# Routed expert rows moved by indirect DMA a job ahead, with early splits and packed weights

**Profiler page.** How to read it: one execution, slowest core, us unless ns; L and a number is a source line. 1 busy time by engine, 2 the same in 40 slices (tenths; PEclk the granted TensorE clock), 3 DMA queues, 4 the chain that set the end, 5 groups by cost and what they waited for, 6 DMA issues and landing times.

```text
span 2017.4 us, 26784 instructions
## 1 busy us (share of the span) xinstructions
PE 1883.5 (93%) x10184; PEld 1597.8 (79%) x10184; DVE 1460.1 (72%) x1386; ACT 1143.1 (57%) x994; POOL 460.3 (23%) x149
## 2 busy tenths in 40 slices
PE   7778978999877898899999999999999999999999
PEld 6667878999876787788787787887878878778787
DVE  5966463462297646688787887879878878788787
ACT  4233534434424244477676776767767767677675
POOL 5644455778565355000000000000000000000000
PEclk9878989999988798899999999999999999999999
DMA  6332333555433232699898998998989989899895
GB/s 178 103 105 76 113 105 125 168 167 178 138 103 107 81 106 93 231 367 364 288 367 306 360 365 289 372 333 323 364 292 370 364 285 376 300 356 365 294 364 187
DMA packets 256823, 495.74 MB, mean 246 GB/s; under 512 B 11882, under 2 KB 85866, under 8 KB 256762
## 3 DMA queue, kind: packets, MB, share of 16 engines
q1 hardware_dynamic: 256762, 494.88, 69.6%
HBM read 493.80 MB, written 1.05 MB: 245 GB/s over the span
## 4 chain that ended last, share of the span: by engine, by line
PE 74%; DVE 14%; ACT 5%; issue 5%; POOL 0%; DVEq 0%; ACTq 0%
PE bank L979 49%; PE bank L707 16%; DVE cy L1306 4%; PE bank L929 3%; ACT w_hi L1194 2%; PE bank L1024 1%; DVE qkT L1364 1%; DVE rstd L1362 1%; ACT w_hi L1065 1%; DVE hacc L1579 1%; DVE w_lo L1588 1%; PE bank L830 1%; PE bank L840 1%; PE bank L722 1%; DVE gates L1441 1%
## 5 line engine op out<-in xcount | busy, mean ns | idle before, releaser
L1588 DVE TENSOR_TENSOR w_lo<-raw,w_hi 128x2048 fp32r<-128x2048 f32 x378 | 862.6, 2289 | 184.8 <-ACT w_hi L1194 183.9
L1194 ACT ACTIVATE w_hi<-raw 128x2048 fp32r<-128x2048 f32 x378 | 723.6, 1917 | 241.7 <-PE bank L979 241.6
L630 POOL TENSOR_TENSOR w_lo<-raw,w_hi 128x2048 fp32r<-128x2048 f32 x91 | 429.1, 4726 | 327.9 <-ACT w_hi L1065 327.9
L979 PE MATMUL bank<-w_hi,xg_hi 128*128 128x512 f32 x1008 | 403.3, 400 | 14.6 <-DVE w_lo L1588 7.7
L979 PE MATMUL bank<-w_hi,xg_lo 128*128 128x512 f32 x1008 | 400.4, 397 | 0.0
L707 PE MATMUL bank<-hn_hi,w_hi 128*128 128x272 f32 (+1 forms) x1152 | 356.4, 309 | 44.3 <-POOL w_lo L630 17.9
L707 PE MATMUL bank<-hn_hi,w_lo 128*128 128x272 f32 (+1 forms) x1152 | 344.3, 299 | 0.0
L707 PE MATMUL bank<-hn_lo,w_hi 128*128 128x272 f32 (+1 forms) x1152 | 344.1, 299 | 0.0
L979 PE MATMUL bank<-w_lo,xg_hi 128*128 128x512 f32 x1008 | 276.2, 396 | 0.0
L707 PEld LDWEIGHTS bank<-hn_hi,w_hi 128*128 128x128 f32 x1152 | 231.2, 201 | 56.5 <-issue 21.5
L979 PEld LDWEIGHTS bank<-w_hi,xg_hi 128*128 128x128 f32 x1008 | 189.8, 188 | 60.9 <-DVE w_lo L1588 11.6
(11 more groups left out here) (264 smaller groups left out, 1831.6 us busy)
## 6 DMA issues: line engine op xcount, KB each, us to landing
raw<-in_w_e_gate SPq DMA_DIRECT2D x126, 1024.0 KB, 6.1
raw<-in_w_e_up SPq DMA_DIRECT2D x126, 1024.0 KB, 6.3
raw<-in_w_e_down SPq DMA_DIRECT2D x126, 1024.0 KB, 5.9
raw<-in_w_in SPq DMA_DIRECT2D x42, 1024.0 KB, 5.2
raw<-in_w_ff_gate SPq DMA_DIRECT2D x11, 1024.0 KB, 5.4
raw<-in_w_ff_up SPq DMA_DIRECT2D x11, 1024.0 KB, 5.3
raw<-in_w_ff_down SPq DMA_DIRECT2D x10, 1024.0 KB, 5.2
raw<-in_w_out SPq DMA_DIRECT2D x8, 1024.0 KB, 5.2
```

What stands on the lines that cost most here:

```text
L630: pool.tensor_tensor(block_shape(w_lo, n % SPLIT, n), block_shape(raw, n % RING, n), block_shape(w_hi, n % SPLIT, n).bitcast(F32), ALU.sub ...
L979: mm = nc.tensor.matmul(bank[:, :], lhs, w[:, k, c:c + BANK], start=(first and n == 0), stop=(last and n == total - 1))
L1194: a_(w_hi[:, b % SPLIT, :], raw[:, b % RAW, :], ACT.Copy).then_inc(hi_ready, 1)
L1588: v.tensor_tensor(w_lo[:, b % SPLIT, :], raw[:, b % RAW, :], w_hi[:, b % SPLIT, :].bitcast(F32), ALU.subtract).then_inc(lo_ready, 1)
```

**Timings so far.**

| | before |
|---|---|
| median time, 3 runs | 2019.46 us |
| span of the profiled execution | 2017.4 us |
| TensorE matmuls busy | 1883.5 us (93%) |
| VectorE busy | 1460.1 us (72%) |
| ScalarE busy | 1143.1 us (57%) |
| GpSimd busy | 460.3 us (23%) |
| HBM read | 493.80 MB |
| expert stage, first to last product | 843.8 to 2009.9 us |

**Reference program.**

```python
def swiglu(h, wg, wu, wd):
    return (jax.nn.silu(h @ wg) * (h @ wu)) @ wd

def moe_swiglu(h, w_router, b_router, w_e_gate, w_e_up, w_e_down):
    B, L, D = h.shape
    hf = h.reshape(B * L, D)
    logits = (hf @ w_router).astype(jnp.float32) + b_router.astype(jnp.float32)
    top_v, top_i = lax.top_k(logits, TOP_K)                      # TOP_K = 2
    gates = jax.nn.softmax(top_v, axis=-1)
    combine = jnp.sum(jax.nn.one_hot(top_i, N_EXPERTS, dtype=jnp.float32) * gates[..., None], axis=1)
    out = jnp.zeros((B * L, D), jnp.float32)
    for e in range(N_EXPERTS):
        y = swiglu(hf, w_e_gate[e], w_e_up[e], w_e_down[e])
        out = out + combine[:, e:e + 1] * y.astype(jnp.float32)
    return out.astype(h.dtype).reshape(B, L, D)

def reference(...):
    h = jnp.concatenate([meta, x], axis=1)
    for l in range(DEPTH):                                       # DEPTH = 2
        h = h + mixer_block(rms_norm(h, norm_mix[l]), ...)       # attention, conv and pooling branches
        hn = rms_norm(h, norm_ffn[l])
        h = h + (swiglu(hn, ...) if l % 2 == 0 else moe_swiglu(hn, ...))
    return h[:, N_META:]
```

**Change tried.** The gathering matmuls are left for the first job alone. From there on the normed tokens lie as rows in DRAM (`xs_rows`); VectorE and a small matmul work out which token stands in each slot of the next job, GpSimd fetches these rows by an indirect DMA while the job before runs, and TensorE turns them with 8 transposes ahead of that job's last down product. The scattering matmuls and the additions from PSUM go: ScalarE scales the result rows by their gates on the way out of PSUM, and GpSimd adds them to the rows of the output in DRAM by an indirect DMA that accumulates. Empty slots point at spare rows. ScalarE and VectorE split the next job's first two blocks before the loop turns. The expert weights are packed on the host so that each block is 128 rows of 8 KB in the order of use. Declarations, semaphores and constants are left out below.

```diff
--- before.py
+++ after.py
@@ -18,9 +18,34 @@
 BANKS = 8
+def expert_sequence(blocks):
+    seq = []
+    for i in range(blocks):
+        seq += [(kind, i, h) for kind in "gu" for h in range(2)]
+        seq += [("d", i - 1, h) for h in range(2)] if i else []
+    return seq + [("d", blocks - 1, h) for h in range(2)]
+def pack_experts(gate, up, down):
+    experts, d, d_fe = gate.shape[1:]
+    seq = expert_sequence(d_fe // BANK)
+    packed = np.empty((experts, len(seq), P, d // 2 * BANK // P), gate.dtype)
+    for b, (kind, i, h) in enumerate(seq):
+        if kind == "d":
+            r = (2 * i + h) * 2 * P
+            part = down[0][:, r:r + 2 * P, :]
+        else:
+            r = h * d // 2
+            part = (gate if kind == "g" else up)[0][:, r:r + d // 2, i * BANK:(i + 1) * BANK]
+        k, n = part.shape[1] // P, part.shape[2]
+        packed[:, b].reshape(experts, P, k, n)[:] = part.reshape(experts, k, P, n).transpose(0, 2, 1, 3)
+    return packed
 def trunk_program(nc, x, meta, norm_mix, w_in, b_in, q_norm, k_norm, w_attn_o, conv_w, conv_b, conv_ln_g,
...
@@ -97,15 +122,13 @@
     RAW, SPLIT = 7, 3
     FB = ET // 4
-    ESEQ = []
-    for i in range(FB):
-        ESEQ += [(kind, i, h) for kind in "gu" for h in range(2)]
-        ESEQ += [("d", i - 1, h) for h in range(2)] if i else []
-    ESEQ += [("d", FB - 1, h) for h in range(2)]
+    ESEQ = expert_sequence(FB)
     EB = len(ESEQ)
+    assert w_e.shape[1] == EB and w_e.shape[3] == HB
     epos = {b: n for n, b in enumerate(ESEQ)}
     assert EB % RAW == 0 and EB % SPLIT == 0
+    AHEAD, SLOTS_AT = 2, 3
     MAX_JOBS = EXPERTS + 2 * SEQ // (P + 1)
     TABLE = MAX_JOBS + 1
...
@@ -286,7 +316,7 @@
         ytok = at("experts", "ytok", [P, D])
         tok_sq = ytok[:, :]
         psel = at("experts", "psel", [P, 2, P])
-        pgat = at("experts", "pgat", [P, 2, P])
+        xrow = at("experts", "xrow", [P, D])
...
@@ -560,14 +586,8 @@
             def expert_block(e, b):
-                kind, i, h = ESEQ[b]
-                if kind == "d":
-                    r = (2 * i + h) * 2 * P
-                    src = w_e_down[0][bass.ds(e, 1), r:r + 2 * P, :].rearrange("a (k p) n -> p (a k) n", p=P)
-                else:
-                    w, r = (w_e_gate if kind == "g" else w_e_up), h * D // 2
-                    src = w[0][bass.ds(e, 1), r:r + D // 2, i * BANK:(i + 1) * BANK].rearrange("a (k p) n -> p (a k) n", p=P)
-                dst = raw[:, b % RAW, :].rearrange("p (k n) -> p k n", k=2 if kind == "d" else 4)
+                src = w_e[bass.ds(e, 1), b].rearrange("a p n -> p (a n)")
+                dst = raw[:, b % RAW, :]
                 sp.dma_start(dst, src).then_inc(landed[b % RAW], 16)
...
@@ -579,27 +599,27 @@
                     sp.dma_start(gbc, norm_ffn[DEPTH - 1:DEPTH, :].broadcast_to([P, D])).then_inc(s_gbc, 16)
                 expert_block(0, b)
+            sp.wait_ge(rows_zeroed, 1)
+            sp.dma_start(xs_rows[SEQ:SEQ + SPARE, :], xrow[:, :]).then_inc(s_xs, 16)
+            sp.wait_ge(xs_ready, 2)
+            for j in range(2):
+                sp.dma_start(xs_rows[j * P:(j + 1) * P, :], xs[:, j, :]).then_inc(s_xs, 16)
             sp.wait_ge(routed, 3)
             last = sp.value_load(n_jobs[0:1, 1:2], min_val=EXPERTS - 1, max_val=MAX_JOBS - 1)
             with sp.Fori(0, last) as job:
-                e_up, e_down = (sp.value_load(job_table[0:1, 0, bass.ds(job, 1)], min_val=0, max_val=EXPERTS - 1) for _ in range(2))
+                e0 = sp.value_load(job_table[0:1, 0, bass.ds(job, 1)], min_val=0, max_val=EXPERTS - 1)
                 for b in range(RAW, EB):
                     sp.wait_ge(lo_ready, job * EB + (b - RAW + 1))
-                    expert_block(e_down if ESEQ[b][0] == "d" else e_up, b)
+                    expert_block(e0, b)
                 e1 = sp.value_load(job_table[0:1, 0, bass.ds(job + 1, 1)], min_val=0, max_val=EXPERTS - 1)
                 for b in range(RAW):
                     sp.wait_ge(lo_ready, job * EB + (b + EB - RAW + 1))
                     expert_block(e1, b)
-            for b in range(RAW, EB):
+            for b in range(RAW, EB + AHEAD):
                 sp.wait_ge(lo_ready, last * EB + (b - RAW + 1))
-                expert_block(EXPERTS - 1, b)
-            for n, (j, half) in enumerate((j, half) for j in range(2) for half in range(2)):
-                sp.wait_ge(added, last * 4 + (4 + n + 1))
-                sp.dma_start(out[0, j * P:(j + 1) * P, half * BANK:(half + 1) * BANK],
-                             hacc[:, j, half * BANK:(half + 1) * BANK]).then_inc(s_out, 16)
-            sp.wait_ge(s_out, 4 * 16)
+                expert_block(EXPERTS - 1, b % EB)
+            sp.wait_ge(all_written, 1)
         @block.gpsimd
...
@@ -689,6 +716,42 @@
                                        pattern=[[0, HEADS], [-1, n]], channel_multiplier=1).then_inc(fbm_ready, 1)
             split.before(None)
+            wait_taken(pool, ("out", DEPTH - 1, KD - 1))
+            steps.settle()
+            pool.memset(xrow[:, :], 0.0).then_inc(rows_zeroed, 1)
+            pool.wait_ge(rows_zeroed, 1)
+            pool.dma_start(out[SEQ:SEQ + SPARE, :], xrow[:, :]).then_inc(s_out, 16)
+            for j in range(2):
+                wait_taken(pool, ("htok", 2 * j + 1))
+                pool.dma_start(out[j * P:(j + 1) * P, :], hacc[:, j, :]).then_inc(s_out, 16)
+            pool.wait_ge(routed, 3)
+            pool.wait_ge(s_xs, 3 * 16)
+            pool.wait_ge(s_out, N_OUT * 16)
+            jobs = pool.value_load(n_jobs[0:1, 0:1], min_val=EXPERTS, max_val=MAX_JOBS)
+            def hold_for(count):
+                pool.wait_ge(held_step, count)
+                pool.tensor_tensor(held[:, :], spare[:, 0:1], spare[:, 1:2], ALU.add).then_inc(held_step, 1)
+            pool.tensor_tensor(held[:, :], spare[:, 0:1], spare[:, 1:2], ALU.add).then_inc(held_step, 1)
+            with pool.Fori(0, jobs) as job:
+                pool.wait_ge(slots_ready, job * 5 + 8)
+                pool.wait_ge(x_turned, job * 2 + 2)
+                hold_for(job * 2 + 1)
+                pool.indirect_dma_start(xrow[:, :], None, xs_rows[:, :], bass.IndirectOffsetOnAxis(slot_next[:, 0:1], 0)).then_inc(s_gather, 16)
+                pool.wait_ge(y_taken, job * 2 + 4)
+                pool.wait_ge(s_out, job * 16 + 16 * N_OUT)
+                hold_for(job * 2 + 2)
+                pool.indirect_dma_start(out[:, :], bass.IndirectOffsetOnAxis(slot_now[:, 0:1], 0), ytok[:, :], None,
+                                        compute_op=ALU.add).then_inc(s_out, 16)
+            pool.wait_ge(s_out, jobs * 16 + 16 * N_OUT)
+            pool.wait_ge(held_step, jobs * 2 + 1)
+            pool.tensor_tensor(held[:, :], spare[:, 0:1], spare[:, 1:2], ALU.add).then_inc(all_written, 1)
         @block.tensor
...
@@ -980,34 +1043,28 @@
                             n += 1
                 return mm
-            def scatter(job):
-                for u in range(4):
-                    j, half = u // 2, u % 2
-                    wait_scalar(pe, job, half - 2)
-                    nc.tensor.matmul(psum[4 + u][:, :], pgT[:, j * P:(j + 1) * P], ytok[:, half * BANK:(half + 1) * BANK],
-                                     start=True, stop=True).then_inc(scattered, 1)
+            def turn_slots(sums):
+                for j in range(2):
+                    mm = nc.tensor.matmul(sums[:, 0:3], psel[:, j, :], ids[:, j, 0:3], start=(j == 0), stop=(j == 1))
+                mm.then_inc(ids_ready, 1)
+            pe.wait_ge(sel_ready, 3)
+            for u in range(2):
+                bank = psum[4 + u]
+                for d in range(4):
+                    kt = 4 * u + d
+                    for j in range(2):
+                        mm = nc.tensor.matmul(bank[:, d * P:(d + 1) * P], xs[:, j, kt * P:(kt + 1) * P],
+                                              psel[:, j, :], start=(j == 0), stop=(j == 1))
+                mm.then_inc(x_turned, 1)
+            turn_slots(psum[3])
             with pe.Fori(0, jobs) as job:
                 def block_split(b):
                     pe.wait_ge(lo_ready, job * EB + (b + 1))
-                pe.wait_ge(sel_ready, job * 4 + 4)
-                for u in range(2):
-                    bank = psum[1 + u]
-                    for d in range(4):
-                        kt = 4 * u + d
-                        for j in range(2):
-                            mm = nc.tensor.matmul(bank[:, d * P:(d + 1) * P], xs[:, j, kt * P:(kt + 1) * P],
-                                                  psel[:, j, :], start=(j == 0), stop=(j == 1))
-                    mm.then_inc(e_full, 1)
-                scatter(job)
-                for j in range(2):
-                    tr = nc.tensor.transpose(psum[3][:, j * P:(j + 1) * P], pgat[:, j, :], ident[:, :])
-                tr.then_inc(e_full, 1)
                 def product(kind, i, bank):
...
@@ -1019,15 +1076,27 @@
                 def turn(i):
```

(205 more changed lines are left out.)

**Estimate beforehand.** TensorE was taken to set the expert stage's time, with about 9.8 us a job lost between jobs. From 2019.5 us, minus 58 and 4, plus 4 and some 2, it predicted 1963 us, range 1950 to 1983.

**Effect.** Faster: a run takes 2.7% less time than it did.

The changed kernel takes 1963.99 us (median of 4 runs, 1962.99 to 1964.94) against 2019.76 us of the kernel before on the same chip (4 runs): a ratio of 0.9726, 95% interval 0.9712 to 0.9739. The profiled execution has a span of 1963.1 us, 54.3 us less than the 2017.4 us of before.

A forecast was written before the change was run, and what follows sets the result against it.

The forecast's parts named there:

- one central claim: Passage between expert jobs: about 8 us from last down product to next job's first product; a job 7.2 us shorter.
- Two terms: Savings forecast in the expert stage: 58 us from eight passages between jobs, and 4 us from the first job.
- 2 us held back for extra DMA and longer instruction waits: Whole kernel: some 2 us added to the forecast sum for extra DMA and longer instruction waits.
- The size of the passage: Expert stage: a job takes about 123.2 us instead of 130.45 us, 7.2 us less.
- The 1.0 us wait for block 2: Passage: ScalarE's start and split parts make 6.6 us against 5.6 us of products covered, so about 1 us of waiting.
- the 0.88 us for eight transposes: Passage, TensorE: eight transposes come back, costing twice the 0.44 us that four take.
- half a microsecond: Each job, VectorE: half a microsecond allowed for the slot arithmetic.
- 8 passages give 58 us: Between expert jobs: 7.2 us saved a job, 58 us over eight passages.
- The first job: First expert job: without scatter and additions it saves 4 us.
- The end: After the last product, 7.5 us before; 4 us more allowed for GpSimd's queue to describe and add scaled rows in DRAM.
- DMA, the main doubt: Expert stage: DMA in use throughout five rounds at 369 GB/s; the shorter job again wants 369 GB/s.
- run the ring of weights dry: Slower case: accumulating DMA blocks the weights' stream each job for over 8 us, ending at about 2030 us; slower 0.04.

**Why the prediction came out right, and which of its terms did not.**

The forecast was 1963 us, from one central claim: between two expert jobs TensorE lost 8 us to gather and scatter matmuls and to splits that began late, and with both moved away only about 2 us would come back. The time was 1963.99 us, and the claim holds. Two terms were too favourable by 9 us together, and what made up for most of that was 4 us from a place that was not looked at, an end 1 us cheaper than allowed, and 2 us held back for extra DMA and longer instruction waits. That the mechanism was right is shown; that the total came within 1 us is luck.

- **The cause.** The passage between jobs got shorter, because TensorE no longer runs gather and scatter matmuls there and, but for 1.3 us, no longer waits for splits of the next job's weights: a job takes 123.99 us after 130.45 us, and the 8 passages between nine jobs give 51.7 of the 54.3 us between the profiled spans. It takes both parts. Row DMAs and packed weights with no early splits took 2031.03 us, 11 us more than before; early splits with the matmul gather and scatter took 2011.08 us, 9 us less; together 1963.99 us, 56 us less. Two chains of nearly equal length ran side by side in the passage: gather and scatter on TensorE (first product 7.2 us after the last one when alone), and results out of PSUM, table load and first split on ScalarE and VectorE (6.9 us when alone). Gather and scatter were only taken off together, so what each is worth by itself is not shown.
- **The size of the passage.** A job was forecast at 123.2 us. The 1.0 us wait for block 2 was 1.3 us, as the results' way out of PSUM, now scaled by the gates, takes ScalarE 1.27 us instead of 1.09 us; the 0.88 us for eight transposes was 0.87 us. Missing were 0.34 us of slot matmuls on TensorE and 0.8 us of slower products, 118.4 us a job in place of 117.6, most of it because 72 matmuls take 16.87 us (one round in each job 16.97) instead of 16.80; half a microsecond had been put down for VectorE's slot arithmetic, and that did not show. So the term "8 passages give 58 us" was mis-sized; they gave 51.7 us. The step from 16.80 to 16.87 us is in the kernels with row DMAs and in none of those without them, with packed weights or not; its cause is open.
- **The first job.** It was to gain 4 us. It gained 1.3: from the last addition to hT to the first product it went from 24.1 to 22.3 us, and the job itself got 0.5 us longer. The gather matmuls took 5.9 us after 5.3 us, and the scatter's 3.4 us had been hiding the split of the gathered rows, 0.61 us on ScalarE and 0.70 us on VectorE, which now stands in the open.
- **The end.** The allowance was 4 us more; it was 2.9 us (10.45 after 7.5), of which the accumulating DMA itself takes 5.87 us.
- **DMA, the main doubt.** It did not bind, and the accumulating DMAs did not run the ring of weights dry. The kernel before with packed weights alone took 2018.58 us, ratio 0.9997, and the full change without packing 1964.46 us against 1963.99 us. The stage ran at 358 GB/s, and in the list of waits no split waits for a transfer. That DMA was in use for 1.00 of a steady stretch of before was no sign of a limit.
- **What was not forecast.** What runs ahead of the experts ends 4.0 us earlier: the last addition to hT, the activations of the layers, starts at 815.8 us instead of 819.8 us. All five kernels with row DMAs have it (815.0 to 815.9 us), with packing or not and with 0, 2 or 3 blocks ahead; packing alone (819.8) and early splits alone (820.6) don't. It builds up on the way, before any row DMA has run: the last addition of the first layer starts at 524.7 us instead of 528.0 us. It comes with something in the program of the row DMAs, and what that is stays open. It filled part of the gap that the first two terms left: 51.7 + 1.3 + 4.0 - 2.9 is 54.1 us of 54.3.

The tile views of the kernel before and of the changed kernel show that addition's first and last start:

```profile
L1465 DVE TENSOR_TENSOR hT<-bank,hT x16: 423/432/442, 292.2 to 819.8; 128x272 f32<-128x272 f32 x8, 128x256 f32<-128x256 f32 x8
...
L1548 DVE TENSOR_TENSOR hT<-bank,hT x16: 424/434/442, 291.3 to 815.8; 128x272 f32<-128x272 f32 x8, 128x256 f32<-128x256 f32 x8
```

**What to carry to other kernels.**

Draw the passage between two stages as chains side by side and price each to its end: here one was 7.2 us and the other 6.9 us. Shortening the split chain alone was worth 9 us of 56, and taking away gather and scatter alone cost 11. Before taking matmuls off TensorE's idle stretch, ask what its clock will do: the hole must go as well as the work. And when a prefetch is deepened by one and nothing is gained, look at the total work of the engine that prepares the blocks, not at the block that was waited for.

**What the runs showed of the hardware.**

- **The clock falls in a hole of 6.9 us.** In the kernel before, the passage kept TensorE busy for 7.22 of 8.08 us with gather and scatter matmuls and the granted clock stayed at 1.00. With those matmuls gone and no early splits TensorE stood still for 6.9 us, and the next products ran at a granted clock of 0.50 (1.2 of 2.4 GHz): 72 matmuls took 18.70 and 19.60 us in the two passages looked at instead of 16.87 us. With 14 useless matmuls in the place of the hole the granted clock stayed at 1.00 and that round took 16.85 us. With holes of 1.3 us, as in the changed kernel, the clock stayed at 1.00. The Trainium skill, TensorE: Matmul & The Clock Gate, "Part 1: The HAM clock gate", puts it so: "the default state is throttled, and activity releases the throttle". By that rule, the trace agrees: 0.50 is what the first products after the hole got.

Windows of the kernel before, its passage between two jobs (length, busy us by engine, granted clock, DMA share, GB/s):

```profile
1227.10:1235.18 8.08, 7.22 (x43) 5.03 (x42) 3.71 (x4) 8.02 (x8) 0.00 (x0) 1.00 0.10 34
```

- **A table load costs its 1.28 us and no more here.** In the changed kernel's timeline the results end at 1086.05 us, the load runs from 1086.07 us, and the next split starts at 1087.36 us. The Trainium skill, ScalarE: Activation LUTs, "What ACT_TABLE_LOAD costs", gives about 2.66 us for a switch, a drain of 1.38 us among it; the trace shows 1.31 us from the results' end to the split's start, and the measurement decides.

```profile
1084.78 1.27 ACT L1297 ACTIVATE ytok<-bank,gate_now 128x512 f32<-128x512 f32 x2 [0.89 <-PE bank L1042]
1086.07 1.28 ACT L1275 ACT_TABLE_LOAD   x1
1087.36 3.72 ACT L1275 ACTIVATE w_hi<-raw 128x2048 fp32r<-128x2048 f32 x2
```

- **Row DMAs beside a full stream.** Each issue of an accumulating row DMA took GpSimd 1.6 us, and it landed up to 10.7 us after it, 9.2 us in the median; the last one took 5.9 us, where no weights flow (DMA share 0.00 from 1947 to 1955 us). While the next job runs, that lateness costs nothing, as no engine's products or splits wait for it; at the end it is paid in full.

```profile
L750 POOL DMA_INDIRECT out_y<-ytok,slot_now x9: 1585/1597/1627, 963.1 to 1954.9; - x9
...
DMA to landing us min/median/max: 5.9/9.2/10.7
```
